# Low parts of the weight halves 8 to 15 on GpSimd instead of VectorE, ahead of its state-space tables

## What was changed

The low parts of halves 8 to 15 are taken off VectorE's list and put on GpSimd's, in order, after it has cleared `taps` and ahead of its wait for the state-space coefficients. GpSimd's `low` now also looks up the width of a block of the first pass. TensorE waits on GpSimd's counter for these halves. (`EARLY` is 4, so the list is 8 to 15.)

```diff
-POOL_LOW = [n >= NA + 56 or (n >= NA + 34 and n % 3 != 1) for n in range(NHALF)]
+POOL_FIRST = range(2 * EARLY, 2 * EARLY + 8)
+POOL_LOW = [n in POOL_FIRST or n >= NA + 56 or (n >= NA + 34 and n % 3 != 1) for n in range(NHALF)]
...
             def low(n):
                 if n >= NHALF or not POOL_LOW[n]:
                     return
-                m, s, r = ORDERS[1][HALVES[n][1]][1], HI_SLOT[n], RAW_SLOT[n]
+                p, j = HALVES[n][:2]
+                m, s, r = ORDERS[p][j][1], HI_SLOT[n], RAW_SLOT[n]
                 pool.wait_ge(w_hi_ok, n + 1)
...
             G.memset(taps[:], 0.0).then_inc(taps_zero, 1)
 
+            for n in POOL_FIRST:
+                low(n)
             pool.wait_ge(bbar_ok, 2)
             pool.wait_ge(pow_ok, 1)
             pool.wait_ge(c_mat_T, 2)
```

## The program it belongs to

```python
h = _rmsnorm(x, g_pre) * (1.0 + scale) + shift
z = h @ w_in                                   # 1152 tokens x 2048 by 2048 x 5712
q, k, v, iq, ik, iw, za, u, zs = _split_cols(z)
...
# state-space tables, from the weights alone
lam_dt = lam * jnp.exp(log_dt)[:, None]
lam_bar = jnp.exp(lam_dt)
b_bar = ((lam_bar - 1.0) / lam)[..., None] * lax.complex(b_re, b_im)
decay = jnp.exp(lam_dt[None] * jnp.arange(1, t_len + 1)[:, None, None])
```

## Where the time went without the edit

| What | Value |
| --- | --- |
| Median of three runs | 2142.62 us |
| Profiled execution, and its span | 2140.94 us, 2139.0 us |
| TensorE, multiplications, busy | 2055.6 us (96%) |
| VectorE busy | 1275.3 us (60%) |
| ScalarE busy | 740.5 us (35%) |
| GpSimd busy | 467.5 us (22%) |
| TensorE busy, 190 to 210 us and 210 to 230 us | 15.20 and 15.72 of 20 us |
| GpSimd busy, 150 to 210 us and 210 to 230 us | 0.00 of 60 us and 11.78 of 20 us |
| High part on ScalarE, mean of 180 | 1052 ns |
| Eviction `z_sb` on ScalarE, mean of 76 | 618 ns |
| From one multiplication to the next, 384 and 512 columns | 0.17 and 0.23 us |

### One profiled run, no edit

The page is one execution under the profiler, slowest core; times in us unless marked ns, Lnnn a source line. Parts: engine busy times, 40 slices in busy tenths (PEclk is TensorE's granted clock), DMA queues, the critical chain, the costliest instruction groups (busy, mean ns, idle before and its releaser), DMA issues.

```text
span 2139.0 us, 32767 instructions
## 1 busy us (share of the span) xinstructions
PE 2055.6 (96%) x12820; PEld 1816.4 (85%) x12820; DVE 1275.3 (60%) x2298; ACT 740.5 (35%) x1325; POOL 467.5 (22%) x657
## 2 busy tenths in 40 slices
PE   4789999999999999999999999999899999999998
PEld 3468899999999999999989889999677777887886
DVE  4228543587888793245578999855667562223453
ACT  5231222323323324332243254553445533222240
POOL 0000541992011011103345646600000000000100
PEclk9899999999999999999999999999999999999999
DMA  9973666444554354377765747634322323225753
GB/s 357 342 202 102 167 182 175 104 123 122 146 131 115 92 158 155 91 193 242 207 199 164 211 113 209 181 125 142 79 60 61 102 55 94 77 77 175 260 166 118
DMA packets 432379, 324.71 MB, mean 152 GB/s; under 512 B 122937, under 2 KB 377441, under 8 KB 430681
## 3 DMA queue, kind: packets, MB, share of 16 engines
q1 hardware_dynamic: 427618, 302.70, 48.6%
q0 software_dynamic: 4176, 16.78, 2.2%
q10 hardware_dynamic: 432, 3.15, 0.4%
HBM read 264.52 MB, written 62.23 MB: 153 GB/s over the span
## 4 chain that ended last, share of the span: by engine, by line
PE 81%; DVE 11%; SPq 3%; ACT 2%; DMA 1%; issue 1%; POOL 0%; DVEq 0%; ACTq 0%; POOLq 0%
PE ps_z L1782 15%; PE ps_z L1784 14%; PE ps_z L1783 14%; PE ps_l L3213 3%; PE ps_l L3215 3%; PE ps_l L3214 3%; PE ps_l L2657 3%; PE ps_o L2692 3%; DVE top L1608 2%; SPq L608 1%; PE ps_t L2668 1%; PE ps_o L3214 1%; PE ps_o L3215 1%; PE ps_o L3213 1%; PE ps_t L3213 1%; PE ps_t L3214 1%
## 5 line engine op out<-in xcount | busy, mean ns | idle before, releaser
L1782 PE MATMUL ps_z<-h_hi_a,w_hi 128*128 128x384 f32 (+2 forms) x1264 | 439.3, 348 | 2.3 <-DVE w_lo L1421 2.3
L1784 PE MATMUL ps_z<-h_hi_a,w_lo 128*128 128x384 f32 (+2 forms) x1264 | 429.5, 340 | 0.0
L1783 PE MATMUL ps_z<-h_lo_a,w_hi 128*128 128x384 f32 (+2 forms) x1264 | 429.1, 339 | 0.0
L1421 DVE TENSOR_TENSOR w_lo<-w_raw,w_hi 128x1024 fp32r<-128x1024 f32 (+1 forms) x132 | 182.6, 1390 | 272.1 <-ACT w_hi L1120 271.1
L1782 PE MATMUL ps_z<-h_hi_b,w_hi 128*128 128x384 f32 (+1 forms) x720 | 248.5, 345 | 4.4 <-DVE w_lo L1421 4.3
L1782 PEld LDWEIGHTS ps_z<-h_hi_a,w_hi 128*128 128x128 f32 (+1 forms) x1264 | 237.3, 188 | 16.5 <-issue 4.7
L1120 ACT ACTIVATE w_hi<-w_raw 128x1024 fp32r<-128x1024 f32 (+1 forms) x180 | 186.3, 1052 | 179.5 <-PE ps_z L1784 175.3
L1784 PE MATMUL ps_z<-h_hi_b,w_lo 128*128 128x384 f32 (+1 forms) x720 | 241.5, 335 | 0.0
L1783 PE MATMUL ps_z<-h_lo_b,w_hi 128*128 128x384 f32 (+1 forms) x720 | 241.1, 335 | 0.0
L1784 PEld LDWEIGHTS ps_z<-h_hi_a,w_lo 128*128 128x128 f32 (+1 forms) x1264 | 237.1, 188 | 4.7
L1783 PEld LDWEIGHTS ps_z<-h_lo_a,w_hi 128*128 128x128 f32 (+1 forms) x1264 | 237.3, 188 | 3.8
(11 more groups left out here) (578 smaller groups left out, 3972.2 us busy)
## 6 DMA issues: line engine op xcount, KB each, us to landing
w_raw<-in_w_in SPq DMA_DIRECT2D x176, 512.0 KB, 4.3
wada<-in_w_ada SPq DMA_DIRECT2D x32, 1024.0 KB, 11.8
o_raw<-in_w_out SPq DMA_DIRECT2D x84, 256.0 KB, 3.0
wg<-in_w_ada SPq DMA_DIRECT2D x32, 512.0 KB, 5.7
slabs<-in_w_out SPq DMA_DIRECT2D x44, 256.0 KB, 4.3
zt<-z_sb SPq DMA_DIRECT2D x28, 384.0 KB, 3.1
slabs<-in_x_prompt POOLq DMA_DIRECT2D x8, 1024.0 KB, 7.9
zt<-z_sb SPq DMA_DIRECT2D x36, 192.0 KB, 4.0
```

Source lines behind the costliest of these rows:

```text
L1421: V.tensor_tensor(w_lo[r][:, :, 0:m], w_raw[r][:, :, 0:m], w_hi[s][:, :, 0:m].bitcast(F32), ALU.subtract).then_inc(w_lo_ok, 1)
L1782: M(out, hi, H_HI[p][:, kk, cols], start=kk == 0, stop=False)
L1783: M(out, hi, H_LO[p][:, kk, cols], start=False, stop=False)
L1784: return M(out, lo, H_HI[p][:, kk, cols], start=False, stop=kk == KB - 1)
```

## Measured

Change in run time: +0.55%.

The kernel became slower: 2153.88 us (median of 5 runs, 2151.18 to 2158.57) against 2142.62 us (median of 5, 2140.89 to 2146.48). The ratio is 1.0055, with a 95% interval of 1.0038 to 1.0072. The profiled execution took 2153.43 us, its span is 2151.5 us, 12.5 us above that of before.

The account below looks back on a forecast made before the run. TensorE was taken to be held up by VectorE's state-space tables; three waits of 9.0 us become one of about 10 us, the 5.2 us gain is given back: 2143.3 us, no change, range 2139.5 to 2147.0 us.

Parts of the forecast that it names:

- the relief that was to pay for GpSimd's longer queue: First pass: TensorE's first two waits (2.3 and 2.9 us) go, a gain of 5.2 us, given back at GpSimd's first table.
- The copied output coefficients ready 6 us or more earlier: VectorE's chain, first pass: five low parts of about 1.22 us leave it, half 9's leaves its head; coefficients some 6 us earlier.
- TensorE's second transpose of the coefficients: TensorE, first pass: reached 5.2 us sooner, near 205.2 instead of 210.4 us.
- The low part of half 15 ahead of GpSimd's first table: GpSimd's queue: low part waits for half 13's end, eviction and high part; table starts near 212.4 instead of 211.7 us.
- some 0.5 us for signals: Between half 13's end and GpSimd's first table: allowance added to steps 1.5, eviction 0.6, high part 1.05, low part 2.5 us.
- The table in 8.1 us: GpSimd's first table: from near 212.4 to near 220.5 us, ending 0.7 us later than before; 8.1 us was its earlier time.
- The way to the slower side: The one long wait lowers TensorE's clock, GpSimd's low parts stretch beside VectorE: 5 us, ending at 2148 us; slower 0.14.

## Looking back

### Why the prediction was wrong

The forecast was 2143.3 us, no change, 2139.5 to 2147.0 us; the kernel took 2153.88 us, 11.3 us more than before. The main cause is that GpSimd's low parts (the subtractions that make `w_lo`) do not run beside the chain of small instructions with which VectorE builds the state-space tables, but hold it up, so that the relief that was to pay for GpSimd's longer queue never came: six VectorE instructions of about 0.2 us took 2.3 to 2.5 us, each until the low part beside it had ended. With those six low parts cut to an eighth on GpSimd, the rest of them left out, and half 15 still ahead of the table as changed, the kernel took 2144.28 us, close to the forecast.

- **The copied output coefficients ready 6 us or more earlier: the step that failed.** The forecast took the low parts out of VectorE's chain at 1.2 us each and put nothing in their place. The chain did start 4.7 us earlier (160.81 instead of 165.50 us), since the low part of half 9 no longer stood ahead of it, but it then took 52.0 instead of 44.8 us: 5.7 us out, 12.8 us in. The coefficients came at 212.77 instead of 210.33 us. TensorE's second transpose of the coefficients (the transposes, below), forecast 5.2 us earlier, began 2.4 us later (212.88 instead of 210.44 us), after a wait of 8.1 us.
- **The low part of half 15 ahead of GpSimd's first table: right, and undersized.** It was forecast that this low part, which cannot begin until TensorE has ended half 13, puts the table 7.2 us behind the start of the transposes (212.4 - 205.2); it came 8.0 us behind (220.87 - 212.88), and 1.3 us before the change. The size hangs on the clock: in two executions of the kernel with half 15 alone on GpSimd the table came 6.6 us behind with TensorE at the higher of its two levels, and 9.0 us with it at the lower. The 7.2 us had some 0.5 us for signals, which no run shows: the low part begins 0.07 us behind the end of its high part, and the table right behind the low part. With half 15 alone put back on VectorE the kernel took 2146.64 us, 7.2 us less than the changed one. With half 15 alone on GpSimd it took 2152.26 us, 10.1 us over the kernel before.
- **The table in 8.1 us: it took 9.35 us** (220.87 to 230.22 us). In its new place it meets VectorE's next table work, and both are stretched: three of GpSimd's four products of 1.1 us took 1.50 to 1.62 us, while its two sums took 1.66 and 1.65 us instead of 2.15 and 1.30 us; VectorE's products and sums of 0.75 us took 1.5 to 1.8 us.
- **The way to the slower side: named at half its size, and only half of it right.** The forecast spoke of a lower clock and of low parts that stretch, 5 us together. The low parts did not stretch (2.37 to 2.60 us; the mean of the second pass is 2.51 us); VectorE's instructions did. The clock did fall: granted 0.71 from 205 to 215 us where it had been 1.00, and the rest of half 13, now on the path to the table, took 4.15 instead of 2.70 us from the transposes' start to its eviction.

The sum in the traces: the transposes 2.4 us later, the table 6.7 us further behind them (8.0 - 1.3), 1.3 us more for the table, 10.4 us together. The two losses do not simply add: half 15 alone on GpSimd, the longer queue, costs 10.1 us; halves 8 to 14 alone, the blocked chain, cost 4.4 us; both together cost 11.3 us. One thing that the two share is the clock: the stretch that the queue put on the path runs at the lower level in some executions, and in two traces of the kernel with half 15 alone on GpSimd this stretch was 2.70 and 4.89 us long. That this is the whole overlap of 3.2 us is not shown. How often it is so in the runs without a trace stays open, as does the reason for the last 2.1 us between the two spans: 0.6 us come between 1322 and 1363 us of the changed kernel, where TensorE waits 0.8 instead of 0.2 us for ScalarE's `ik_rows`, and 1.6 us between 1752 and 1756 us, where eight of its multiplications of 512 columns start 0.43 instead of 0.23 us apart, behind a wait of 2.5 instead of 2.3 us. None of the eight moved low parts runs there.

### What to carry to other kernels

Work given to GpSimd beside a busy chain on VectorE can cost VectorE nearly the time that GpSimd takes, here 2.1 us for each low part that had cost VectorE 1.2 us; that an engine is idle in the profile is no sign that it can work beside another. Before putting work at the head of a queue, look at what stands behind it and at what the new work waits for: one subtraction that waits for the end of a half held back a table for which TensorE waits. A change can also put a stretch on the path that was off it before, and with it the clock that this stretch gets: the rest of half 13, off the path before, took 2.70 us at the higher level and up to 4.89 us at the lower.

### What the runs showed of the hardware

GpSimd's subtraction of two SBUF operands held up VectorE's small instructions with one SBUF input (`TENSOR_SCALAR` 128x32, 2.29 instead of 0.18 us; `COPY` 128x32, 2.38 instead of 0.18 us beside half 15's low part in the run with the cut low parts) and with two (`TENSOR_TENSOR` 128x64, 2.47 instead of 0.23 us), to within 0.1 us of the subtraction's end. GpSimd's own time stayed at 2.4 us. The length of the block went with that of the subtraction: at an eighth of its size (0.46 us) the instruction beside it took 0.41 us.

Not every kind of instruction was held. Later in the profiled execution of the changed kernel VectorE replaces values in its scores; one `MATCH_REPLACE8` ran wholly within a low part, the next while GpSimd was idle, and both took 1.21 us:

```profile
1309.58 2.40 POOL L950 TENSOR_TENSOR w_lo<-w_raw,w_hi 128x1024 fp32r<-128x1024 f32 x1
...
1310.27 1.21 DVE L1614 MATCH_REPLACE8 score_b<-top,score_b 128x1024 f32<-128x1024 f32 x1
...
1312.85 1.21 DVE L1614 MATCH_REPLACE8 score_b<-top,score_b 128x1024 f32<-128x1024 f32 x1
```

So the price depends on which instructions stand beside the moved work, and not only on how long both are.

The clock of TensorE after one and the same wait of 2.9 us was not the same in two executions of one kernel, that with half 15 alone on GpSimd: multiplications of 384 columns started 0.17 us apart in one and 0.32 us apart in the other until half 13 had ended.
